# Mixer projections of the own tokens with the weights stationary, and a new order of loads, splits and attention

### What is the reference?

```python
def hgrn2_mixer(x, w_in, lb, g_gain, w_out):
    q, f, i, g = jnp.split(x @ w_in, 4, axis=-1)
    q = jax.nn.silu(q) * (A_DK ** -0.5)
    fg = lb + (1.0 - lb) * jax.nn.sigmoid(f)
    log_f, k, v = jnp.log(fg), 1.0 - fg, i
    # S_t = diag(f_t) S_{t-1} + k_t^T v_t;  o_t = S_t^T q_t, in blocks
    o = rms_norm(o, g_gain) * jax.nn.silu(g)
    return o @ w_out

def swa_sink_mixer(x, w_q, k_sh, v_sh, sinks, w_out, bias):
    q = (x @ w_q) * (B_HD ** -0.5)
    logits = q @ k_band.T + bias            # 16 meta keys and the window
    return (sink_softmax(logits, sink) @ v_band) @ w_out

h = layer_norm(ALPHA * h + mix)
h = layer_norm(ALPHA * h + (silu(gate) * up) @ w_ffn_out)   # gate, up = split(h @ w_ffn_in)
```

### What was edited?

The parts q, g and f of own and side tokens become one pass each over four weight units: 128 weight columns are stationary, the high and low tokens move as 416 columns and then, against the low weights, the high tokens as 208 columns, into four banks. VectorE adds the two halves of each bank; the result already has channels on partitions, so the transposes of queries and gates go, and the gate g is applied after the output has been turned. The tokens are loaded in four pieces with the first weight units. There are 7 raw buffers and 7 split places in the mixer (5 and 6 before). The list of split points changes in the mixer, at the start of FFN 0, in attention; VectorE takes the low parts that GpSimd had in FFN 1, but for three. All small loads are issued in the weight stream's queue. Attention computes scores 2 and 3 together, has a second pair of buffers for turned weights, and its fill-in matmuls are spread as 2, 2, 2 (three at one place before).

```diff
-BATCH_WARM = [0, 0, 3, 0]
-RAW = 5
+BATCH_WARM = [2, 2, 2]
+RAW = 7
...
-RING = 6
+RING = 7
...
+MIX_PASSES = {part: [[0, 1, 2, 3]] for part in "qgf"}
...
-F_TILES = [8, 7, 6, 0, 1, 5, 4, 3, 2]
+F_TILES = [8, 7, 6, 5, 4, 3, 2]
...
-        for part in "qgfi":
-            tiles = {"q": [0, 1], "g": [0, 1], "f": F_TILES, "i": I_TILES}[part]
+        for part in "qgf":
+            for n in range(len(MIX_PASSES[part])):
+                blocks.append(((part, g, f"w{n}"), [((part, g, k), ("x", 0, k)) for k in range(4)]))
+        for part, tiles in (("f", F_TILES), ("i", I_TILES)):
             for t in tiles:
-                x = ("x", t) if t < 2 else ("x", t, g, part)
-                panel((part, g, t), [(part, g, k) for k in range(4)], x)
+                panel((part, g, t), [(part, g, k) for k in range(4)], ("x", t, g, part) if t >= 2 else None)
...
-        n = when.index(min(when))
+        n = min(range(len(when)), key=lambda m: when[m] - 2 * (m >= RING + EXTRA))
...
-    return n < 3 or n >= 12 and n % 4 == 3
+    return n < 3
...
-    points = [("start", 0, None)]
+    points = [(("start", 0), 0, 8)]
     def after(name, most=None):
         points.append((name, DONE[name], most))
     for g in range(NG):
-        for part, tiles in zip("qgfi", ([0, 1], [0, 1], F_TILES, I_TILES)):
+        points.append((("mid", "q", g), DONE[("q", g, "w0")] - 2, None if g > 0 else 1))
+        after(("q", g, "w0"))
+        points.append((("mid", "g", g), DONE[("g", g, "w0")] - 2, None if g > 0 else 0))
+        after(("g", g, "w0"))
+        after(("f", g, "w0"))
+        for part, tiles in (("f", F_TILES), ("i", I_TILES)):
             for t in tiles:
-                after((part, g, t), 2 if (part, g, t) == ("i", NG - 1, I_TILES[-1]) or part == "f" and t == F_TILES[-1]
-                      else None)
+                few = (part, g, t) == ("i", NG - 1, I_TILES[-1]) or (part, t) in (("f", F_TILES[-1]), ("i", I_TILES[6]))
+                after((part, g, t), 2 if few else None)
...
-    after(("oa", 1, 1, 1), 4)
+    after(("oa", 1, 1, 1), 1)
     def ffn(layer, after_turn, after_in):
         for s, (j, t) in enumerate(STEPS[layer]):
             if s > 0:
-                points.append((("turn", layer, j, t), DONE[("in", layer, j, t)] - 2, after_turn))
-            after(("in", layer, j, t), 6 if layer == 0 and s < 3 else after_in)
+                points.append((("turn", layer, j, t), DONE[("in", layer, j, t)] - 2, 5 if (layer, s) == (0, 2) else after_turn))
+            after(("in", layer, j, t), [0, 0, 6][s] if layer == 0 and s < 3 else after_in)
...
-    after(("kv", 1), 4)
+    after(("kv", 1), 2)
     for b in range(BATCHES):
-        points.append((("batch", b), DONE[("qb", 1)], 1))
+        points.append((("batch", b), DONE[("qb", 1)], [0, 2, 2, 2][b]))
...
+        def bias_by_key(sp, to, w, at, heads):
+            src = bass.AP(bias_dram, heads.start * P * VEC_W + at,
+                          [[VEC_W - 1, P], [P * VEC_W, heads.stop - heads.start], [1, w]])
+            sp.dma_start(BF[:, heads, to:to + w], src).then_inc(a_bf, 16)
+        def small_loads(sp):
+            for j in range(2):
+                sp.dma_start(lrow[:, j, :], A["lb_logits"]).then_inc(c_load, 16)
+                sp.dma_start(lt[:, j, :], A["lb_logits_t"]).then_inc(c_load, 16)
+            sp.dma_start(gnT[:, 0:1], A["gnorm"]).then_inc(c_load, 16)
+        def loads(sp, u):
+            if u == ("g", 0, 0):
+                small_loads(sp)
+            if u == ("x", F_TILES[2], 0, "f"):
+                lower_bounds(sp, 0)
+            if u == ("x", I_TILES[6], 0, "i"):
+                lower_bounds(sp, 1)
+            if u == ("oa", 1, 2):
+                sp.wait_ge(h_st, NG * HIST - 4)
+                gain_row(sp, 0)
+            if u == ("oa", 1, 3):
+                sp.wait_ge(h_st, NG * HIST - 2)
+                sp.dma_start(R[0][:, :], A["res0"]).then_inc(r_load, 16)
+            if u == ("in", 0, 0, 0):
+                sp.wait_ge(h_tri, NG * HIST)
+                bias_row(sp, 0)
+            if u == ("in", 0, 0, 1):
+                sp.wait_ge(h_st, NG * HIST)
+                sp.dma_start(R[1][0:SIDE, :], A["res1"]).then_inc(r_load, 16)
+            if u == ("in", 0, 4, 0):
+                rows_used(sp, 0)
+                bias_by_key(sp, 0, OWN, OWN + CHUNK - 1, slice(0, BH // 2))
+            if u == ("in", 0, 5, 0):
+                bias_by_key(sp, 0, OWN, OWN + CHUNK - 1, slice(BH // 2, BH))
+            if u == ("in", 0, 6, 0):
+                bias_by_key(sp, OWN, CHUNK, OWN - 1, slice(0, BH))
+            if u == ("in", 0, 7, 0):
+                bias_by_key(sp, OWN + CHUNK, META, NEAR_W + OWN - 1, slice(0, BH))
+                sp.dma_start(sinkB[:, :], over_rows("sinks", 0, BH)).then_inc(a_bf, 16)
+                sp.dma_start(far[:, :], A["far"]).then_inc(a_bf, 16)
+                gain_row(sp, 1)
+            if u == ("in", 0, 8, 0):
+                bias_row(sp, 1)
+            if u == ("in", 1, 0, 0):
+                rows_used(sp, 1)
+                gain_row(sp, 2)
+            if u == ("in", 1, 0, 2):
+                bias_row(sp, 2)
+            if u == ("in", 1, 5, 0):
+                rows_used(sp, 2)
+                gain_row(sp, 3)
+            if u == ("in", 1, 6, 0):
+                bias_row(sp, 3)
...
+        WIDE_BANK = [3, 7, 0, 1]
+        MIX_IN = 9
+        def wide_free(pe, part, g, m):
+            if part == "g":
+                pe.wait_ge(q_sum, 4 * g + m + 1)
+            elif part == "f":
+                pe.wait_ge(g_sum, 4 * g + m + 1)
+            elif g > 0:
+                if m < 2:
+                    pe.wait_ge(h_exp, g * HIST)
+                else:
+                    block_read(pe, MIX[16 * g - 4 + m])
+        def mix_wide(pe, part, g, n, between=None):
+            ms = MIX_PASSES[part][n]
+            units = dict(BLOCKS)[(part, g, f"w{n}")]
+            for q, (w, x) in enumerate(units):
+                wait_split(pe, UNIT_NO[x])
+                wait_split(pe, UNIT_NO[w])
+                at = PLACE[w]
+                for m in ms:
+                    if q == 0:
+                        wide_free(pe, part, g, m)
+                    to = bank[WIDE_BANK[m]]
+                    for k in (2 * q, 2 * q + 1):
+                        cols = slice(512 * (k % 2) + P * m, 512 * (k % 2) + P * (m + 1))
+                        nc.tensor.matmul(to[:, 0:2 * BOTH], WH[at][:, cols], XB[:, k, :], start=k == 0, stop=False)
+                        i = nc.tensor.matmul(to[:, 0:BOTH], WL[at][:, cols], XB[:, k, 0:BOTH], start=False,
+                                             stop=k == KT - 1)
+                    if m == ms[-1]:
+                        i.then_inc(gemm, 1)
+                    elif q == 3:
+                        i.then_inc(mix_in, 1)
+                if between and q + 1 in between:
+                    between[q + 1]()
...
-                mix_block(pe, "q", g, 0)
-                if g > 0:
-                    state_tensor(pe, g - 1, 0)
-                mix_block(pe, "q", g, 1)
+                mix_wide(pe, "q", g, 0, {2: lambda: state_tensor(pe, g - 1, 0)} if g > 0 else None)
                 if g > 0:
                     out_tensor(pe, g - 1)
-                mix_block(pe, "g", g, 0)
-                mix_block(pe, "g", g, 1)
+                for part in "gf":
+                    mix_wide(pe, part, g, 0)
                 if g == 0:
-                    pe.wait_ge(c_load, N_LOAD)
-                    nc.tensor.matmul(bank[7][0:BH, 0:VEC_W], tab[:, :], hot[:, :], start=True, stop=True)\
+                    pe.wait_ge(c_row, 48)
+                    nc.tensor.matmul(bank[6][0:BH, 0:VEC_W], tab[:, :], hot[:, :], start=True, stop=True)\
                         .then_inc(c_vec, 1)
-                for b, t in enumerate(F_TILES):
+                else:
+                    out_transposes(pe, g - 1)
+                for t in F_TILES:
                     mix_block(pe, "f", g, t)
-                    if b == 0 and g > 0:
-                        out_transposes(pe, g - 1)
-                    if b == 1:
-                        q_transposes(pe, g)
-                for t in range(2):
-                    pe.wait_ge(f_gate, g * 9 + F_TILES.index(t) + 1)
-                    pe.wait_ge(q_ev, g * 2 + t + 1)
-                    n = ROWS[t]
-                    for a in range(GROUP):
-                        m = nc.tensor.transpose(bank[6 + t][:, a * P:a * P + n], QF[t][0:n, a * P:(a + 1) * P],
-                                                ident[0:n, 0:n])
-                    m.then_inc(f_tr, 1)
...
+        def out_gate_vector(dve, g, tiles=(0, 1)):
+            for t in tiles:
+                n = ROWS[t]
+                dve.wait_ge(o_tr, g * 2 + t + 1)
+                dve.wait_ge(g_ev, g + 1)
+                gate = GT[g][:, :, OWN * t:OWN * t + n]
+                src = out_bank(g, t).rearrange("p (k c) -> p k c", c=P)[:, :, 0:n]
```

(168 more changed lines are left out.)

314 lines of the change are left out of this document (116 added, 198 removed).

### What did one profiled run look like?

How to read it: one execution, slowest core, us unless ns; L and a number is a source line. 1 busy time by engine, 2 the same in 40 slices (tenths; PEclk the granted TensorE clock), 3 DMA queues, 4 the chain that set the end, 5 groups by cost and what they waited for, 6 DMA issues and landing times.

```text
span 729.1 us, 10851 instructions; the slowest of 8 cores (712.8 to 729.1 us)
## 1 busy us (share of the span) xinstructions
PE 688.2 (94%) x3418; PEld 552.4 (76%) x3418; DVE 455.5 (62%) x590; ACT 357.1 (49%) x521; POOL 151.2 (21%) x107
## 2 busy tenths in 40 slices
PE   6999999999999999999977999999999789899995
PEld 4677878887787778887754999889977677777774
DVE  3541387764520578747855487677675345899994
ACT  4541365546242656545524354554345644666860
POOL 0055520000254500001130000000005621244440
PEclk9999999999999999999988999999999769999999
DMA  7971389724441422256488397556617556799960
GB/s 222 276 194 46 117 133 156 182 89 125 141 151 45 131 75 85 72 178 205 160 212 283 104 310 250 189 194 219 222 59 189 214 190 219 226 273 323 366 252 29
DMA packets 35735, 129.54 MB, mean 178 GB/s; under 512 B 4080, under 2 KB 4288, under 8 KB 35680
## 3 DMA queue, kind: packets, MB, share of 16 engines
q1 hardware_dynamic: 32256, 116.73, 47.4%
q0 software_dynamic: 3008, 11.62, 9.7%
q10 hardware_dynamic: 416, 0.50, 0.2%
HBM read 124.50 MB, written 4.33 MB: 177 GB/s over the span
## 4 chain that ended last, share of the span: by engine, by line
PE 81%; DMA 6%; DVE 5%; ACT 3%; issue 3%; DVEq 0%; SPq 0%; ACTq 0%
PE bank L568 15%; PE bank L570 15%; PE bank L569 15%; PE bank L1383 8%; DMA raw<-in_weights 5%; PE bank L1486 4%; PE bank L1487 4%; PE bank L1488 4%; PE bank L1384 4%; DVE WL L539 3%; ACT WH L530 2%; PE bank L786 2%; PE bank L645 2%; DMA R<-in_weights 1%; PE bank L790 1%
## 5 line engine op out<-in xcount | busy, mean ns | idle before, releaser
L539 DVE TENSOR_TENSOR WL<-raw,WH 128x1024 fp32r<-128x1024 f32 x142 | 183.0, 1332 | 70.4 <-ACT WH L530 70.2
L530 ACT ACTIVATE WH<-raw 128x1024 fp32r<-128x1024 f32 x157 | 157.3, 1050 | 25.6 <-DMA raw<-in_weights 22.3
L568 PE MATMUL bank<-WH,XB 128*128 128x512 f32 (+1 forms) x280 | 113.0, 403 | 7.9 <-DVE WL L539 6.4
L570 PE MATMUL bank<-WH,XB 128*128 128x512 f32 (+1 forms) x280 | 110.1, 393 | 0.0
L569 PE MATMUL bank<-WL,XB 128*128 128x512 f32 (+1 forms) x280 | 110.1, 393 | 0.0
L568 PE MATMUL bank<-WH,XRH 128*128 128x512 f32 x224 | 90.3, 403 | 0.6 <-DVE WL L539 0.6
L569 PE MATMUL bank<-WL,XRH 128*128 128x512 f32 x224 | 88.8, 397 | 0.0
L570 PE MATMUL bank<-WH,XRL 128*128 128x512 f32 x224 | 88.8, 396 | 0.0
L539 DVE TENSOR_TENSOR XRL<-raw,XRH 128x1024 fp32r<-128x1024 f32 x28 | 37.6, 1348 | 80.9 <-ACT XRH L530 80.9
L1383 PE MATMUL bank<-XB,WH 128*128 128x416 f32 x288 | 87.3, 368 | 0.0
L1384 PE MATMUL bank<-XB,WL 128*128 128x208 f32 x288 | 74.3, 258 | 0.0
(11 more groups left out here) (213 smaller groups left out, 1091.1 us busy)
## 6 DMA issues: line engine op xcount, KB each, us to landing
raw<-in_weights SPq DMA_DIRECT2D x157, 512.0 KB, 5.7
raw<-in_hist SPq DMA_DIRECT2D x28, 512.0 KB, 5.3
bias_raw<-in_weights SPq DMA_DIRECT2D x15, 512.0 KB, 12.4
out_raw<-in_weights SPq DMA_DIRECT2D x8, 512.0 KB, 12.3
bias_scratch<-AO POOLq DMA_DIRECT2D x1, 3712.0 KB, 41.6
R<-in_weights SPq DMA_DIRECT2D x6, 512.0 KB, 10.8
side_raw<-in_weights SPq DMA_DIRECT2D x6, 512.0 KB, 12.0
gainB<-in_ln_gain POOLq DMA_DIRECT2D x4, 512.0 KB, 5.9
```

What stands on the lines that cost most here:

```text
L530: nc.scalar.activation(hi, raw_of(u), ACT.Copy).then_inc(hi_done, 1)
L539: nc.vector.tensor_tensor(lo, raw_of(u), hi.bitcast(F32), ALU.subtract)\
L568: nc.tensor.matmul(to, sh, wh, start=one, stop=False)
L570: m = nc.tensor.matmul(to, sl, wh, start=False, stop=end)
```

### How long did it take before?

| | before |
|---|---|
| median of 3 | 732.79 us (730.32 to 737.63) |
| profiled execution, its span | 730.72 us, 729.1 us (core 1) |
| TensorE busy | 688.2 us, 94% |
| VectorE, ScalarE, GpSimd busy | 455.5, 357.1, 151.2 us |
| chain that ended last | TensorE 81%, DMA 6%, VectorE 5%, ScalarE 3% |
| DMA | 129.54 MB, 178 GB/s |
| TensorE's longest waits | for low halves of hidden rows 8.1 us (5.2 us of it at 397 us), for weight splits 7.1 us and once, at 372 us, 5.4 us; for the exponentials of attention 4.2 us |
| mean granted clock, by core | 0.972 to 0.989 |

### What did the forecast say?

TensorE, busy 94% of the span, was taken to bound the kernel. Savings of 9 + 2.7 + 2 + 6, about 20 us, gave 713 us, between 702 and 728.

### Faster or slower?

Run time went down by 5.6%.

The kernel went from 731.56 us to 691.53 us (medians of four; ratio of the undisturbed runs 0.9443, 95% interval 0.9317 to 0.9568). Run again on another chip, unchanged, it took 685.52 us against 730.84 us (0.9379, 0.9336 to 0.9421). The first figure is the higher one because in three of its four executions two or four cores of the second die have a mean granted clock of 0.966 to 0.969; the fourth took 683.69 us.

A forecast was written before the change was run, and what follows sets the result against it.

The forecast's parts named there:

- the last term of the sum: First FFN steps and attention: new split order and scores brought together cut waits and low clock, 6 us.
- two slices of 10 us: 370 to 380 us at clock 0.66 and 580 to 590 us at 0.50, losing 3.4 and 5 us to the clock.
- a little under a quarter: Share counted as gained, 6 us, of FFN and attention idle time (about 11 and 8 us) plus the slices' clock loss.
- six parts: Mixer: 32 pairs at 0.30 us cost 9.6 us a part, against 11.1 us for 48 matmuls; six parts save 9 us.
- transposes that fall away: Mixer, both groups: eight transposes of a group, 0.68 us, fall away for queries and for gates, 2.7 us.
- 2 us at the start: First product needs 0.73 MB instead of waiting until 11.16 us for 1 MB and its splits: 2 us less.
- The way to the other side: Small loads or the bias table in the weights' queue stall the FFN weight stream; two 10 to 15 us stalls give 738 us.

### Why the forecast had the direction right and the size too small

The forecast was 713 us, 20 us less than before, with 702 to 728 us as its range. The kernel took 691.5 us, 40 us less, and 685.5 us on a chip whose cores kept their clock.

The step that failed is the last term of the sum: 6 us for the waits and the lowered clock at the start of FFN 0 and in attention. There the kernel gained 23.0 us, 10.5 us at the start of FFN 0 and 12.5 us in attention with the projection and norm behind it. This is the main cause of the measured outcome: stalls of TensorE went, and with them the half clock that followed them. Attention's old order put back alone costs 11.5 us of it again. The rest of the gain, 16.2 us, is in the mixer and ahead of it. The forecast had named the right places, but it sized them too small in two ways:

- It read the clock's loss off two slices of 10 us, as 3.4 and 5 us. On the same core, wider windows around the two slices show 6.8 us (36 us at a mean of 0.81) and 12.0 us (30 us at 0.60). The columns are the length, the busy time of PE, PEld, DVE, ACT and POOL, then the mean clock, DMA share and GB/s:

```profile
368.00:404.00 36.00, 26.47 (x99) 18.41 (x100) 18.07 (x21) 10.55 (x16) 4.52 (x5) 0.81 0.88 255
570.00:600.00 30.00, 23.04 (x109) 19.87 (x110) 9.87 (x18) 15.79 (x48) 14.00 (x7) 0.60 0.42 161
```

- With 11 us of idle time in FFN 0 and 8 in attention it had 27.4 us in hand, and it took "a little under a quarter" of it. No row stood behind that share.

The parts one by one:

- **The mixer's passes: the mechanism was right, the terms were off and partly made up for each other.** The forecast read 0.23 us for a matmul of 512 columns and 0.30 us for the new pair, and so 9 us for six parts (three in each of the two groups), 2.7 us for transposes that fall away and 2 us at the start, 13.7 us in all. The mixer and the time ahead of it got 16.2 us shorter, 14.7 us if the 1.5 us are set against it by which the output projection behind it got longer. In group 1 the three parts went from 36.0 us to 29.0 us, 7.0 us where the forecast had 4.5; 1.2 us of it are waits for splits that went too. The pair steps by 0.30 us as read, and the transposes were worth 1.4 us in a group. The start gained only 0.9 us. That the sum came near is in part luck. This rests on the two traces; the mixer's change was not undone alone.
- **The start of FFN 0: the size was wrong, and two causes were not seen.** The forecast counted on the new order of splits. The bias table of 1.6 MB was issued by GpSimd at 368 us, just when the first steps wanted weights. With its issue held back by 67 us, to the wide panels, in the otherwise unchanged kernel before, the stage fell from 43.4 to 39.7 us, and a wait for the low halves of hidden rows (0.4 to 5.2 us) was gone on all cores. The other part is one stall, where a weight's low half comes late because the weights had not landed. Two things cover it, and either is enough: two more raw buffers (the places where weights land before they are split), or the new order of splits. Changed in the kernel after, the old order of splits alone gave 33.6 us, five raw buffers alone 33.0, both together 37.8, against 33.0 with neither. Of the 10.5 us, 3.7 belong to the bias table and 4.8 to buffers and order together. The last 2 us are the same stall, which is 4.7 to 5.7 us long in the kernel before with its bias held back, and 3.1 to 3.6 us with the old order and five buffers; why it is longer there stays open (a sixth instead of a seventh split place in the mixer was not tried).
- **Attention: the size was wrong.** Its old order put back alone cost 11.5 us, 697.0 against 685.5 us. The forecast had the waits and the low clock before it, and then discounted them instead of asking what would be left of them. With scores 2 and 3 made together, a second pair of buffers and fill-in matmuls between, TensorE is idle for 2.1 to 2.4 us on the eight cores between the query projection and the first output product, against 6.5 to 9.0 us with the old order put back, and its clock is at 0.50 for 3.4 us at most. With the old order, the time from the query projection to FFN 1 was 67.5 to 69.8 us on three cores that kept the full clock, against 63.0 to 64.2 us with the new one: the waits and the order are worth 3 to 7 us. On two cores where the clock stood at half for 20 us it was 77.8 and 78.3 us: the clock adds 8 to 11 us. All eight cores count and the slowest sets the time; in all four executions with the old order the core that set it had a mean clock of 0.979 to 0.981, and others kept 0.994 or more. On the mean of the cores the old order brings back only 7.7 us of the 12.5. In the profiled execution before the change the long fall hit five cores, with the old order put back it hit two; what made it more frequent before stays open.
- **FFN 1: not counted.** Before the change GpSimd made every fourth low half there from the 13th unit on. Put back alone, this made the stage 101.2 us on every core instead of 97.7, and the kernel 2.5 us slower. It cost VectorE, whose split of 1.22 us then had a mean of 1.73 us: a split that VectorE began while GpSimd was making one ended only 1.1 us after GpSimd's. The Trainium skill, "GPSIMD Engine Reference", section "1. Specifications", says that GpSimd shares its SBUF interface with VectorE and contends with instructions of two SBUF inputs; the trace agrees, as VectorE's split reads two tensors.
- **More raw buffers elsewhere: not counted.** Five instead of seven cost 9.3 us in the whole kernel. The stages that got longer are the mixer's first group (2.5 us), the wide panels (1.2 us) and FFN 1 (2.8 us).
- **The way to the other side did not come.** The forecast feared that small loads in the weights' own queue would hold the stream back, and took the bias table for 512 KB; it is 1.6 MB, in four loads of which the largest are 512 KB. The first is issued at 360 us, in the first steps of FFN 0, the others in the wide panels. The first steps took 32.9 us and the wide panels 140.5 us (140.8 before). With all four issued together, from 346 us on, the first steps took 33.6 us, and the time changed by nothing measurable.

The terms can't be added one by one: the buffers and the order cover the same stall, and either alone looks worthless when only it is taken out.

### What carries over to other kernels?

Idle time that comes with a fallen clock should be counted whole where a change aims at it, and the clock read over the whole stretch in which it is down: waits and an order worth 3 to 7 us cost 11.5 us here, because the core that was hit set the time. Before a stage is called short of compute or of buffers, look at what small loads are issued in it; issued 67 us later, the same bytes gave 4 us back. And where one protection is undone and nothing changes, undo its partner as well before calling it useless.

### What did the runs show of the hardware?

- The granted clock of two cores of one die stood at 0.81, between the levels of 0.5 and 1.00, from about 583 us on to the end of FFN 1, while TensorE was busy in every us. The other two cores of that die ran the same stage at 1.00. On the two it took 106.5 us, on the others 96.1 to 97.1. The rows are cores 5 and 6 of the kernel after, with the columns of the rows further up:

```profile
600.00:640.00 40.00, 40.00 (x158) 33.19 (x157) 32.25 (x35) 26.64 (x34) 0.00 (x0) 0.81 0.99 322
```

```profile
600.00:640.00 40.00, 40.00 (x180) 32.43 (x179) 35.95 (x39) 28.14 (x36) 0.00 (x0) 1.00 0.99 322
```

- The Trainium skill, "TensorE: Matmul & The Clock Gate", section "Seeing it yourself", describes a level of 13/16, which is 0.81, as a limit that a whole die falls to. The level agrees with the row; here it held on two of the die's four cores, and the measurement decides.
- VectorE and GpSimd, at work on separate weights, take turns: a split of VectorE's (1.22 us alone) that began while GpSimd was making one ended 1.08 or 1.09 us after GpSimd's in 104 of 105 cases and took up to 3.46 us, and one begun before GpSimd's took 1.21 us.
- The same wait does not always cost the same. With attention's old order, waits of 2.8 to 3.0 us for the exponentials were followed by 20 us at half clock on two cores, and a wait of 3.4 us at the same place by none on a third.
